# Weight sums of a seven-product matrix form, moved from GpSimd to VectorE

### Which function is being tuned?

```python
D_MODEL = 1024
D_FF = 4 * D_MODEL
...
def _sq_relu_mlp(x, w_up, w_down):
    return jnp.square(jax.nn.relu(x @ w_up)) @ w_down
```

### What does the change do?

The four sums of each group are issued by VectorE. Those of group 0 of a step stand at up tiles 4 and 5; those of group p + 1 stand behind the low parts of products 2, 3, 5 and 6 of group p. GpSimd's stream in a feed-forward keeps only one partial sum of squares for the next norm.

```diff
@@ def dve_block(n, i, b):
             nc.vector.tensor_tensor(block_at(b, 1), src, block_at(b, 0).bitcast(F32), ALU.subtract)\
                 .then_inc(sg("s_lo"), 1)
+            if p < QUADS - 1 and r in SUMS_AT:
+                dve_sum(n, i, p + 1, SUMS_AT[r])
...
+        def dve_sum(n, i, p, block):
+
+            q = QUADS * step_no(n, i) + p
+            d = pair_dma(q)
+            a21 = ring[:, d % SLOTS + 1, 0:BLK]
+            out = sum_at(q, block)
+            if block == S1:
+                for e in range(2):
+                    nc.vector.wait_ge(w_in[(d + e) % SLOTS], 16 * ((d + e) // SLOTS + 1))
+                ins = nc.vector.tensor_tensor(out, a21, raw(q, A22), ALU.add)
+            elif block == S2:
+                nc.vector.wait_ge(sg("s_sum"), 4 * q + 1)
+                ins = nc.vector.tensor_tensor(out, sum_at(q, S1), raw(q, A11), ALU.subtract)
+            elif block == S4:
+                nc.vector.wait_ge(sg("s_sum"), 4 * q + 2)
+                ins = nc.vector.tensor_tensor(out, raw(q, A12), sum_at(q, S2), ALU.subtract)
+            else:
+                ins = nc.vector.tensor_tensor(out, raw(q, A11), a21, ALU.subtract)
+            ins.then_inc(sg("s_sum"), 1)
+
+        SUMS_AT = {2: S1, 3: S2, 5: S4, 6: S3}
...
@@ def dve_ffn(n, u0, more=True):
+                    for block in {4: (S1, S2), 5: (S4, S3)}.get(j, ()):
+                        dve_sum(n, i, 0, block)
                     for b in EARLY_BLOCKS.get(j, ()):
                         dve_block(n, i, b)
...
-        def pool_sums(n, i, p):
...
         def pool_ffn(n):
-            for i in range(STEPS):
-                for p in range(QUADS):
-                    if i == STEPS - 1 and p == QUADS - 1:
-                        add_squares(nc.gpsimd, 2 * n + 2, [1])
-                    pool_sums(n, i, p)
+            add_squares(nc.gpsimd, 2 * n + 2, [1])
```

More of the change, by code:

```diff
@@ L862, in dve_ffn @@
                         dve_h_lo(2 * n + 2, TURNED[m // 7 * 2 + 1])
-        def pool_sums(n, i, p):
[L866 to L884, removed]
-        def pool_ffn(n):
-            for i in range(STEPS):
-                for p in range(QUADS):
-                    if i == STEPS - 1 and p == QUADS - 1:
-                        add_squares(nc.gpsimd, 2 * n + 2, [1])
-                    pool_sums(n, i, p)
+        def pool_ffn(n):
+            add_squares(nc.gpsimd, 2 * n + 2, [1])
         def pe_small():
```

### What does the profiler show before the change?

The page is one execution under the profiler, slowest core; times in us unless marked ns, Lnnn a source line. Parts: engine busy times, 40 slices in busy tenths (PEclk is TensorE's granted clock), DMA queues, the critical chain, the costliest instruction groups (busy, mean ns, idle before and its releaser), DMA issues.

```text
span 1812.8 us, 34123 instructions
## 1 busy us (share of the span) xinstructions
PE 1679.8 (93%) x13982; PEld 1572.9 (87%) x13982; DVE 1171.1 (65%) x2000; ACT 760.7 (42%) x1405; POOL 463.3 (26%) x443
## 2 busy tenths in 40 slices
PE   6899977889899999999999999788899999999995
PEld 6888855878799999999999998566689999999995
DVE  6599948673647858595873322466764776858595
ACT  5234524433434434342541224566743434435342
POOL 1145300062022214040430000455502222314052
PEclk9999978888999999999999999876789999999997
DMA  7111220100222222222222222111122232222221
GB/s 211 46 59 59 100 71 1 48 3 1 88 82 82 95 71 92 82 83 93 71 89 82 82 82 70 60 50 50 50 84 81 72 105 74 91 82 82 93 71 54
DMA packets 37371, 133.27 MB, mean 74 GB/s; under 512 B 4832, under 2 KB 7856, under 8 KB 36704
## 3 DMA queue, kind: packets, MB, share of 16 engines
q1 hardware_dynamic: 35552, 122.11, 19.8%
q0 software_dynamic: 1088, 6.25, 1.0%
q10 hardware_dynamic: 576, 2.73, 0.5%
HBM read 119.90 MB, written 10.84 MB: 72 GB/s over the span
## 4 chain that ended last, share of the span: by engine, by line
PE 78%; DVE 12%; issue 4%; ACT 2%; DMA 1%; POOL 1%; SPq 1%; POOLq 0%; DVEq 0%; ACTq 0%
PE ps L463 39%; PE ps L647 18%; PE ps L2072 3%; PE ps L452 3%; PE ps L2528 1%; DVE arena L1634 1%; PE ps L2577 1%; DVE best L1636 1%; PE ps L1217 1%; DMA h<-in_x 1%; PE ps L1240 1%; PE ps L1237 1%; DVE wsp L439 1%; DVE arena L1006 1%; PE ps L372 1%
## 5 line engine op out<-in xcount | busy, mean ns | idle before, releaser
L463 PE MATMUL ps<-x_hi,wsp 128*128 128x296 f32 x3840 | 695.7, 302 | 21.7 <-DVE wsp L439 16.0
L463 PEld LDWEIGHTS ps<-x_hi,wsp 128*128 128x128 f32 x3840 | 577.9, 189 | 30.5 <-DVE wsp L439 21.7
L463 PE MATMUL ps<-x_lo,wsp 128*128 128x296 f32 x1920 | 418.3, 299 | 0.0
L435 ACT ACTIVATE wsp<-ring 128x1024 fp32r<-128x1024 f32 x136 | 144.0, 1060 | 525.3 <-PE ps L463 472.2
L463 PEld LDWEIGHTS ps<-x_lo,wsp 128*128 128x128 f32 x1920 | 314.5, 190 | 0.0
L647 PE MATMUL ps<-hid,wst 128*128 128x296 f32 x1536 | 218.8, 300 | 4.3 <-DVE h L838 3.0
L439 DVE TENSOR_TENSOR wsp<-ring,wsp 128x1024 fp32r<-128x1024 f32 x136 | 172.0, 1265 | 77.6 <-ACT wsp L435 76.7
L647 PEld LDWEIGHTS ps<-hid,wst 128*128 128x128 f32 x1536 | 212.5, 188 | 7.3 <-issue 7.3
L875 POOL TENSOR_TENSOR cst<-ring 128x512 f32<-128x512 f32 x32 | 50.0, 1563 | 560.2 <-issue 516.4
L647 PE MATMUL ps<-hid,wsp 128*128 128x296 f32 x1152 | 163.7, 300 | 2.5 <-issue 2.5
L647 PEld LDWEIGHTS ps<-hid,wsp 128*128 128x128 f32 x1152 | 159.4, 188 | 4.1 <-DVE wsp L721 4.1
(11 more groups left out here) (394 smaller groups left out, 2766.9 us busy)
## 6 DMA issues: line engine op xcount, KB each, us to landing
ring<-in_w SPq DMA_DIRECT2D x200, 512.0 KB, 3.2
arena<-in_shgrn SPq DMA_DIRECT2D x8, 512.0 KB, 3.6
out_hgrn_s<-arena SPq DMA_DIRECT2D x8, 512.0 KB, 2.9
arena<-in_kvpages SPq DMA_DIRECT2D x16, 192.0 KB, 2.5
h<-in_x SPq DMA_DIRECT2D x4, 592.0 KB, 8.3
out_y<-xn SPq DMA_DIRECT2D x1, 2368.0 KB, 7.7
arena<-in_sdelta POOLq DMA_DIRECT2D x1, 2048.0 KB, 8.1
out_delta_s<-arena POOLq DMA_DIRECT2D x1, 2048.0 KB, 7.4
```

Source lines behind the costliest of these rows:

```text
L435: nc.scalar.activation(wsp[:, j % 2, 0, :], ring[:, j % SLOTS, :], ACT.Copy).then_inc(w_hi, 1)
L463: mm = nc.tensor.matmul(ps[:, 2 * (j % 2) + e, 0:HALF], a[:, k * P:(k + 1) * P], b[:, k, e * HALF:(e + 1) * HALF], start=(k == order[0] an ...
```

### How fast was the old version?

| | value |
|---|---|
| time, median of 3 runs | 1812.25 us (1812.14 to 1817.66) |
| profiled execution: its time, its span | 1814.62 us, 1812.8 us |
| mean granted TensorE clock | 0.94 |
| TensorE matmul busy | 1679.8 us (93%) |
| VectorE busy | 1171.1 us (65%) |
| ScalarE busy | 760.7 us (42%) |
| GpSimd busy | 463.3 us (26%) |
| second feed-forward, 1424 to 1782 us: TensorE, VectorE busy | 356.20 us, 270.24 us |
| one kind of sum on GpSimd (L875) | 32 of 1563 ns mean |

### What was predicted before the run?

The prediction took TensorE to bound both feed-forwards, so only its stalls counted. A net loss of 0.3 us at the turn in each of eight steps made 2.4 us, giving 1814.5 us, range 1809 to 1820.

### What happened to the run time?

New time over old: 1.0027, so close to no change.

The kernel with the change took 1822.66 us (median of 20 runs), the kernel before on the same chips 1817.46 us (also 20); the ratio is 1.0027 with a 95% interval of 1.0015 to 1.0038. That is 4.9 us more, 2.7 to 6.9. Note that the kernel before itself stands 5 us higher over these twenty runs than over the first three of them, which are the three shown above; the ratio, not the absolute time, tells what the change did. (One run of the changed kernel, of 2397.24 us at a mean granted clock of 0.624, is left out of the ratio.)

What follows compares the result with a forecast made beforehand.

Steps and rivals of the forecast that it cites:

- TensorE sets the time, and only its stalls count: Both feed-forwards: TensorE is busy 341.64 of 345 us in the first; the change can only move its few stalls or create new ones.
- A sum costs VectorE about 0.61 us: The 128 sums added to VectorE: 0.61 us each, estimated from a low part of the same 128x512 shape, 78 us in all.
- GpSimd's sums slow VectorE, and their end gives time back: VectorE's low parts, differences and splits of half a tile beside GpSimd's sums: some 1.1 us given back in each place.
- The sums fit among the products, where VectorE has slack: Among the products of the feed-forwards: VectorE, busy 257.96 of 345 us in the first, has room for the added sums.
- The turn loses a net 0.3 us, eight times: Turn from up to down products: VectorE 0.9 us sooner, then two sums (1.2 us) before the third add; 2.4 us over eight steps.
- The first stall may go: Turn from up to down products, each step: TensorE's first stall, 0.17 us, may vanish.
- The way to the other side: At the turn: ScalarE keeps pace, both stalls (0.5 us) vanish, 4 us gained, 1808 us; faster by over 0.3% had chance 0.05.
- The outcome held likeliest: Whole kernel: time within 0.3% of the kernel before, chance 0.76; slower by over 0.3% had 0.19, faster 0.05.

### Why was the prediction half right?

Main cause: at the turn from the up products to the down products of each step, VectorE makes two sums ahead of the third add into `h`, for which TensorE waits. They cost 1.2 us, of which 0.75 us had been gained ahead of them. The sixth product of a step starts 9.51 us behind the first instead of 9.05, a step takes 99.97 us instead of 99.47 (99.96 instead of 99.50 in the second feed-forward), and eight steps lose 3.9 of the measured 4.9 us (2.7 to 6.9); no trace places the other 1.0, which is within the interval. With these two sums moved behind the third add, and nothing else, the kernel took 1812.68 us, 0.9976 (0.9963 to 0.9988) of the kernel before, where the change as made stands at 1.0027.

- TensorE sets the time, and only its stalls count: right. Its idle time in the two feed-forwards rose from 5.2 to 10.2 us, and the kernel lost 4.9. VectorE, with nearly the same busy time before and after, set the loss only by what it did ahead of one add.
- A sum costs VectorE about 0.61 us: right, 0.60 from start to start.
- GpSimd's sums slow VectorE, and their end gives time back: right, and by more than was said. VectorE's busy time is 1171.0 us after and 1171.1 before, with 128 operations more. With GpSimd made busy again in the changed kernel, by 128 operations whose results nothing reads, VectorE's operations of 0.68 us took up to 1.53, and the kernel 1873.42 us. The Trainium skill says the same: by its page "SBUF — State Buffer", section "Who interferes with whom", a VectorE instruction with two SBUF inputs contends with a GpSimd instruction that reads SBUF, and one with at most one SBUF input, outside the two-port modes, does not. The trace agrees: 1.53 us for 0.68 with two inputs from SBUF, 0.45 us as ever for the adds with one.
- The sums fit among the products, where VectorE has slack: right. With the sums of groups 2 and 3 alone on VectorE, all behind the turn, the ratio was 0.9995 (0.9985 to 1.0005).
- The turn loses a net 0.3 us, eight times (four sums in place of the time lost beside GpSimd bring VectorE 0.9 us sooner, and two sums of 1.2 us then stand ahead of the third add): the place and the direction were right, the size of the net was not, and this is the step that failed. The 1.2 us came out as forecast. The gain of 0.9 us measured 0.75: the time lost beside GpSimd was estimated at 3.3 us from three slow operations of 1.1 us each, and came out at 3.15, while four sums took 2.4. A difference of 0.3 between two terms near 1 is moved by half of itself by such an error: it measured 0.46 between the first and the sixth product and 0.46 to 0.50 by the whole step, 3.9 us in all for the 2.4 forecast, a ratio of 1.0021 for 1.0012 (the measured interval begins at 1.0015).
- The first stall may go: it went, from 0.17 us to none, and bought nothing. The fourth and fifth product came sooner, and the sixth, which waits for the add, waited longer, 1.15 us for 0.34.
- The way to the other side, in which the gain carries past the two sums, both stalls vanish and 4 us come back: it did not come with the sums where the change put them, but both stalls did vanish once the two stood behind the add, and the kernel gained 4.4 us. The two stalls were priced at 0.5 us a step, the waits that the profile shows; without them a step took 98.73 us for 99.47, 0.74 less.
- The predicted time of 1814.5 us started from 1812.25 us, the median of three runs. Over twenty runs the kernel before took 1817.46. That offset of 5 us, and not the mechanism, is why the upper end of 1820 us was passed: 1812.25 us and the measured loss of 4.9 make 1817.2. The outcome held likeliest, a change within 0.3%, did come, but at 0.27% and with an interval that reaches 0.38%.

### What carries over to other kernels?

An engine with idle time on average can still be the one that all wait for in a stretch of 10 us. When work is moved to it, list what stands in its stream ahead of the instruction that the bottleneck waits for, and place the new work behind that instruction: here two of the same sums in a step, moved by two adds, turned a loss of 0.3% into a gain of 0.2%. Read what a wait costs from one start to another, without it and with it, and not from the idle time alone: waits of 0.17 and 0.34 us were worth 0.74 us a step. Where a forecast is the difference of two terms of about the same size, take both from rows to 0.1 us, or widen the range.

### What did the runs show of the hardware that was not expected?

GpSimd's work was not free while it was off the path: VectorE's busy time did not grow at all (1171.1 us before, 1171.0 after) when it took over 128 sums of 685 ns, since 72 us left its low parts (197.3 us to 160.2), its differences of half a tile (32.1 to 14.7) and its splits of half a tile (39.6 to 22.1).

With both engines at work, stalls were followed by a lower TensorE clock. Windows of 4 us at the second step's turn, in the kernel with GpSimd made busy (columns: busy us of TensorE, its weight loads, VectorE, ScalarE, GpSimd; granted clock; DMA):

```profile
700.00:704.00 4.00, 2.01 (x10) 1.79 (x9) 3.33 (x9) 2.40 (x6) 0.00 (x0) 0.82 0.00 0
704.00:708.00 4.00, 4.00 (x23) 3.79 (x22) 3.82 (x8) 3.71 (x8) 0.00 (x0) 0.75 0.41 131
708.00:712.00 4.00, 4.00 (x32) 4.00 (x31) 4.00 (x7) 1.47 (x3) 3.42 (x3) 1.00 0.14 19
```

From 700 to 704 us TensorE was busy for 2.01 us, with a wait of 1.99 us, and its granted clock was 0.82 on average; in the next 4 us it was busy throughout at 0.75; then the clock was back at 1.00. These averages are a mix of its two levels of 1.2 and 2.4 GHz. The product that starts behind the wait, at 702.49, lasts 3.04 us to the start of the next, where one takes 1.64 us at the full clock (four in 6.54 us, 687.88 to 694.42, in the changed kernel). Not every such wait did this: in the first step of the same run a wait of 2.00 us ended at 597.71, and in the window around it, 596 to 600 us, TensorE was busy for 2.29 us at 1.00. Why one did and the other did not stays open. In the changed kernel itself, with one stall of 1.15 us in a step, the granted clock of both feed-forwards stayed at 1.00.
